# A two-layer hybrid block on one Trainium2 core: the low parts of every second expert tile are formed on GpSimd instead of VectorE

## The chip, the cores and the metric

The program runs on one core of a Trainium2 chip. The metric is the device time of one execution, in microseconds (us). The kernel before was timed in 3 runs: 4148.45, 4151.37 and 4160.85 us, median 4151.37 us. The engines are named as in the profile: PE (TensorE; PEld is its weight load), DVE (VectorE), ACT (ScalarE), POOL (GpSimd), SP (SyncE, which here only issues transfers).

## What is computed

Two layers (`DEPTH = 2`) of a hybrid mixer, a cross-attention to a memory and a feed-forward of 16384 experts, each followed by a layer norm, for 512 tokens of width 1024 in float32. The change lies in the feed-forward:

```python
def peer_ffn(x, w_pq, sub_keys, expert_u, expert_v):
    ...
    scores = jnp.einsum('bshcd,hcnd->bshcn', q, sub_keys)
    top_v, top_i = lax.top_k(scores, PEER_TOPK)
    ...
    best_v, best_pos = lax.top_k(cand, PEER_TOPK)
    gate = jax.nn.softmax(best_v, axis=-1)
    ...
    def block(args):
        xt, it, gt = args
        h = jax.nn.gelu(jnp.einsum('ted,td->te', expert_u[it], xt))
        return jnp.einsum('te,ted->td', gt * h, expert_v[it])
```

## The kernel before

All weights pass through PE as tiles of 128x1024 float32 (512 KB). A tile is used as the sum of two float16 parts, high and low, so that each product takes three float16 matmuls (L116 to L118). A ring of `RING = 4` places holds the tiles: `wf[k]` the float32 tile, `wh[k]` and `wl[k]` its parts. One tile goes through these hands: SP loads it into `wf[k]` (`load_tile`, L80); ACT writes the high part, 256 times the weight rounded to float16, as soon as PE is done with the place's last tile (`split_high`, L85, its instruction on L89); DVE writes the low part, 256 times the weight less the high part (`split_low`, L92, its instruction on L95); PE waits for that (`wait_tile`). One semaphore, `split_done`, counts the low parts of all places in order.

The **U stage** of `experts` (from L1290) multiplies every expert's row of `peer_u` with tokens 128 to 511 and applies the gelu: 128 slots a layer, one tile each, 32 rounds of the ring. Slot j does this:

- PE projects tile j (24 matmuls of 384 columns) into one of two banks.
- ACT, in `hidden(j)`, applies the gelu (L1486), then writes the high part of tile j + 4 into the place that tile j has left, and issues the transfer of the result to memory.
- DVE, in `slot(j)`, writes the low part of tile j + 4 (L95).

DVE does the routing in the same slots, in an order written out by hand. A layer begins with 16 slots that choose the experts of the first 128 tokens. Three **sections** of 28 slots follow, each for 128 more tokens (slots 16 to 43, 44 to 71, 72 to 99): 12 slots of `select` (top-16 searches: L1583 to L1587 and the sum L1618), 4 slots that turn places into indices (`picked`, L1595 to L1597), 4 plain slots, and 8 slots of `chunk` (L1659 to L1663: one-hot matrices in float16, two chunks a slot, which PE multiplies on L1426 and L1427). Slots 100 to 127 hold none of this. The experts of tokens 0 to 127 are not in these products: POOL gathers their 128 rows of `peer_u` one by one (an indirect transfer, L1556, into a ring of `GR = 4` rows), and DVE takes the dot product of each (`dots(j)`, L1607), about one in each slot from 20 to 99 and 42 in the last 28 slots. A row is gathered when the dot product four rows before it is done.

The order within a slot on DVE is `slot(j)`, the routing, `dots(j)` in `select`; `chunk`, `slot(j)`, `dots(j)` in the chunk slots. When the last dot product is done, SP goes on loading tiles for the V stage, which multiplies with `peer_v` (L1444 to L1446) and is the second half of `experts`.

```python
        def slot(j):
            split_low(m, dve, R_0 + R_PQ + 1 + j // RING, j % RING)
...
            for j in spread_slots(tt):
                step.restart()
                for n in range((j - spread_slots(tt).start) * CPH, (j - spread_slots(tt).start + 1) * CPH):
                    chunk(tt, n)
                slot(j)
                dots(j)
```

Of the kernel before, what the change touches and what calls it, by code (L numbers as in the profile page):

```python
# [10 lines left out]
ACT = mybir.ActivationFunctionType  # L11
# [66 lines left out]


def load_tile(m, sp, src, r, k):  # L80
    sp.wait_ge(m.split_done, r * RING + k + 1)
    sp.dma_start(m.wf[:, k, :], src).then_inc(m.loaded[k], 16)


def split_high(m, act, r, k, slot=None):  # L85
    slot = k if slot is None else slot
    act.wait_ge(m.loaded[k], r * 16 + 16)
    act.wait_ge(m.tile_used, r * RING + k + 1)
    m.nc.scalar.activation(m.wh[:, slot, :], m.wf[:, k, :], ACT.Copy, scale=WS).then_inc(m.high_done, 1)  # L89


def split_low(m, dve, r, k, slot=None):  # L92
    slot = k if slot is None else slot
    dve.wait_ge(m.high_done, r * RING + k + 1)
    m.nc.vector.scalar_tensor_tensor(m.wl[:, slot, :], m.wf[:, k, :], WS, m.wh[:, slot, :],  # L95
                                     ALU.mult, ALU.subtract).then_inc(m.split_done, 1)

# [5 lines left out]


def wait_tile(m, pe, r, k):
    pe.wait_ge(m.split_done, r * RING + k + 1 + RING)


def project(m, out, slot, xh, xl, n, order=range(KT), part=slice(0, KT)):
# [195 lines left out]
def setup(nc, m, a):  # L307
# [4 lines left out]
    with nc.Block() as block:  # L312
# [30 lines left out]
        @block.vector  # L343
        def _(dve):
            step = Steps(dve, m.dve_step)
            dve.sem_inc(m.split_done, RING)
# [94 lines left out]
def mixer(nc, m, a, layer):  # L441
# [445 lines left out]

    def vector(dve):
        step = Steps(dve, m.dve_step)
        dve.sem_inc(m.split_done, 2 * RING)  # L890
# [184 lines left out]
def memory(nc, m, a, layer):  # L1075
# [11 lines left out]
    def sync(sp):  # L1087
        for n in range(T_MQ, T_PQ):
            load_tile(m, sp, a.proj[layer, n], n // RING, n % RING)
        for n in range(T_PQ, T_PQ + SKIPPED):  # L1090
            sp.wait_ge(m.split_done, n + 1)
            sp.sem_inc(m.loaded[n % RING], 16)

    def tensor(pe):
# [111 lines left out]
    def vector(dve):  # L1206
# [25 lines left out]
        for f in range(N_MO):  # L1232
            n = T_MO + f
            if f < RING:
# [4 lines left out]
        dve.wait_ge(m.split_done, T_PQ + RING)  # L1239
        dve.sem_inc(m.split_done, SKIPPED)  # L1240
        ln_params(m, dve, m.ln_mem, par)
        for k in range(RING):
            split_low(m, dve, R_0, k)
# [31 lines left out]
def dots_of_slot(j):  # L1275

    early, late, spread_end = R_PICK * RING + 4, 42, EB - R_LAST * RING

    def upto(j):
        if j <= early:  # L1280
            return 0
        if j <= spread_end:
            return (j - early) * (N_SEL - late) // (spread_end - early)
        return N_SEL - late + (j - spread_end) * late // (EB - spread_end)
    return range(upto(j), upto(j + 1))


def experts(nc, m, a, layer):
# [175 lines left out]
    def scalar(act):  # L1464
# [82 lines left out]
        ln_act(m, act, m.ln_ffn, B[1], par)  # L1547

    def gpsimd(pool):
        pool.wait_ge(m.idx_ready, 1)  # L1550
        pool.wait_ge(m.x_saved, 16)
        pool.wait_ge(m.xtok_in, 1)
        for i in range(N_SEL):
            if i >= GR:
                pool.wait_ge(m.dots, i - GR + 1)
            pool.indirect_dma_start(urow[:, i % GR, :], None, a.urows,  # L1556
                                    bass.IndirectOffsetOnAxis(ap=uidx[:, i:i + 1], axis=0))\
                .then_inc(m.u_in[i % GR], 16)
        pool.wait_ge(m.gates_out, 16 * STORES * ST_N)
        rows = a.experts.rearrange("l e p d -> (l e p) d")  # L1560
        for i in range(N_SEL):
            if i >= GR:
                pool.wait_ge(m.added, i - GR + 2)
            pool.indirect_dma_start(vrow[:, i % GR, :], None, rows,  # L1564
                                    bass.IndirectOffsetOnAxis(ap=vidx[:, i:i + 1], axis=0))\
                .then_inc(m.v_in[i % GR], 16)
        ln_pool(m, pool, m.ln_ffn, par)

    def vector(dve):
# [182 lines left out]


INPUTS = "x mem positions freq mask par proj experts urows keys uq ukv glu bz cz".split()
SEMAPHORES = """split_done tile_used high_done params weights s_x s_small s_pool s_ang s_sin evac lat_sq lat_sum
# [13 lines left out]
def program(nc, inputs, out, depth=DEPTH):  # L1769
    with ExitStack() as ctx:  # L1770
        def sb(name, shape, dt=F32):
# [10 lines left out]
        (m.split_done, m.tile_used, m.high_done, m.params, m.weights, m.s_x, m.s_small, m.s_pool,  # L1782
         m.s_ang, m.s_sin, m.evac, m.lat_sq, m.lat_sum, m.lat_done, m.up, m.rot, m.rot_done,
         m.ssm_exp, m.ssm_args, m.ssm_trig, m.table, m.ssm_bu, m.ssm_mul, m.ssm_prod, m.ssm_read,
         m.ssm_y, m.sb_z, m.sb_sp, m.sb_t, m.sb_w, m.sb_wm, m.sb_o, m.sb_y, m.mla_sc, m.mla_nm, m.mla_e,
# [6 lines left out]
         m.gw_used, m.multiplied, m.prod_high, m.prod_done, m.out_done, m.xtok_turned, m.xtok_in, m.idx_ready,  # L1792
         m.dots, m.dots_gelu, m.added, m.x_saved, m.x_back, m.second_hot) = sems
        m.loaded = [ctx.enter_context(nc.semaphore(f"loaded{k}")) for k in range(RING)]
        m.g_out = [ctx.enter_context(nc.semaphore(f"g_out{k}")) for k in range(2)]
        m.gw_in = [ctx.enter_context(nc.semaphore(f"gw_in{k}")) for k in range(RING)]
        norms = []
# [8 lines left out]
        nums = [s.num for s in [*sems, *m.loaded, *m.g_out, *m.gw_in, *(s for _, own in norms for s in own)]]  # L1806
        m.sem_first, m.sem_last = min(nums), max(nums)
        assert m.sem_last - m.sem_first + 1 == len(nums)

# [145 lines left out]
```

## Time and profile before

| | |
|---|---|
| median of 3 runs | 4151.37 us |
| the profiled execution | 4151.34 us, of which the span of its instructions is 4149.6 us |
| PE busy | 3540.8 us, 85% of the span |
| DVE busy | 3029.3 us, 73% |
| ACT busy | 1480.0 us, 36% |
| POOL busy | 1198.2 us, 29% |
| low parts on DVE (L95), all stages | 656, 803.1 us |
| U stage of the first layer | about 784 to 1545 us of the span |
| V stage of the first layer | about 1545 to 2080 us |

A share of busy time is a mean over stages that have different limits. So the page comes first, to see which engine is busy in which part of the span, and then the views of the U stage alone: the engines' busy time by stretch, what each engine waits for there, and the instructions in order of time. In the listings by line, a row gives the line, the engine, the operation, out<-in, shapes and count, then the busy time (us) and the mean of one (ns), then the engine's idle time before these instructions and what ended it. In the order of time, a row gives start and duration (us); the bracket is the idle time before it and what ended that. SPq and ACTq are the instructions that issue transfers.

### The profile page before, as it was taken

To read this page: it belongs to the slowest core of one execution; us is meant where nothing else is said; L and a number is where in the kernel's file an instruction comes from. 1 tells how busy PE (TensorE), PEld (TensorE's weight loads), DVE (VectorE), ACT (ScalarE), POOL (GpSimd) and SP (SyncE) were. 2 spreads that over 40 slices of the span, in tenths; PEclk is the share of its full clock that TensorE was granted. 3 is DMA by queue.
4 is the path that set the end of the run, shared out by engine and by line. 5 is a ranking of instruction groups with operands and counts; after the bars stand their busy time and mean duration, and the time that the engine had idled before them with its cause. 6 is when DMAs were issued, how large, how long until landed. Compare 5 with 4: busy or idle time off the path is not lost. (4 is left out here: it accounts for less than half of the span.)

```text
span 4149.6 us, 58841 instructions
## 1 busy us (share of the span) xinstructions
PE 3540.8 (85%) x19870; PEld 2009.7 (48%) x19870; DVE 3029.3 (73%) x5056; ACT 1480.0 (36%) x1972; POOL 1198.2 (29%) x1248
## 2 busy tenths in 40 slices
PE   6887988977786889999987889889687868899997
PEld 3433643544453555666543336435353535566664
DVE  4666533599899768888856665336999996788887
ACT  3323432324352533333343134233252534333333
POOL 0761000012222244444317700000122222444443
PEclk9877999988898999999988789999898989999998
DMA  4000312345867799999740003123467778999995
GB/s 155 26 1 0 122 51 91 112 159 204 268 222 259 265 378 372 370 369 370 265 129 11 0 12 126 46 92 118 172 208 263 255 249 285 380 380 368 372 368 203
DMA packets 385862, 840.01 MB, mean 202 GB/s; under 512 B 32576, under 2 KB 231232, under 8 KB 384960
## 3 DMA queue, kind: packets, MB, share of 16 engines
q1 hardware_dynamic: 175488, 463.91, 31.2%
q0 software_dynamic: 73728, 268.47, 17.8%
q10 hardware_dynamic: 136512, 106.06, 7.7%
q8 instruction: 58, 0.95, 0.1%
q14 instruction: 76, 0.62, 0.1%
HBM read 731.36 MB, written 106.95 MB: 202 GB/s over the span
## 5 line engine op out<-in xcount | busy, mean ns | idle before, releaser
L116 PE MATMUL ps<-xh,wh 128*128 128x384 f16 (+1 forms) x2880 | 1017.0, 353 | 334.5 <-ACT work L1486 170.0
L95 DVE SCALAR_TENSOR_TENSOR wl<-wf,wh 128x1024 f16<-128x1024 f32 x656 | 803.1, 1226 | 452.6 <-ACT wh L89 433.3
L117 PE MATMUL ps<-xl,wh 128*128 128x384 f16 (+1 forms) x2880 | 1014.8, 352 | 0.0
L118 PE MATMUL ps<-xh,wl 128*128 128x384 f16 (+1 forms) x2880 | 1012.4, 352 | 0.0
L89 ACT ACTIVATE wh<-wf 128x1024 f16<-128x1024 f32 x656 | 690.0, 1052 | 785.4 <-PE ps L1446 600.4
L1556 POOL DMA_INDIRECT xT<-urows,small x256 | 368.0, 1438 | 1349.8 <-DVE xT L1607 935.6
L1444 PE MATMUL ps<-work,wh 128*128 128x384 f16 x2048 | 669.2, 327 | 22.6 <-DVE work L1699 20.5
L1445 PE MATMUL ps<-work,wh 128*128 128x384 f16 x2048 | 669.3, 327 | 0.0
L1446 PE MATMUL ps<-work,wl 128*128 128x384 f16 x2048 | 669.1, 327 | 0.0
L1564 POOL DMA_INDIRECT work<-experts,small x256 | 460.2, 1798 | 546.0 <-DVE work L1708 536.5
L116 PEld LDWEIGHTS ps<-xh,wh 128*128 128x128 f16 x2880 | 289.9, 101 | 601.2 <-ACT work L1486 183.5
L118 PEld LDWEIGHTS ps<-xh,wl 128*128 128x128 f16 x2880 | 290.2, 101 | 249.3 <-issue 29.8
L117 PEld LDWEIGHTS ps<-xl,wh 128*128 128x128 f16 x2880 | 289.6, 101 | 236.4 <-issue 27.0
L1708 DVE SCALAR_TENSOR_TENSOR work<-work,small 128x1024 f32<-128x1024 f32 x256 | 328.7, 1284 | 97.3 <-DVE work L1699 96.2
L1607 DVE SCALAR_TENSOR_TENSOR xT<-xT,work 128x1024 f32<-128x1024 f32 x256 | 310.3, 1221 | 30.7 <-DMA xT<-urows,small 23.9
L1444 PEld LDWEIGHTS ps<-work,wh 128*128 128x128 f16 x2048 | 200.8, 98 | 156.5 <-issue 22.5
L1446 PEld LDWEIGHTS ps<-work,wl 128*128 128x128 f16 x2048 | 200.8, 98 | 133.2 <-issue 1.3
L1445 PEld LDWEIGHTS ps<-work,wh 128*128 128x128 f16 x2048 | 200.7, 98 | 132.2 <-issue 1.2
L202 POOL TENSOR_SCALAR xT<-xT,small 128x512 f32<-128x512 f32 x24 | 52.0, 2172 | 729.9 <-ACT xh L181 729.9
L1530 ACT ACTIVATE work<-ps 128x1024 f32<-128x1024 f32 x96 | 186.7, 2019 | 36.5 <-PE ps L1427 36.5
L1486 ACT ACTIVATE work<-ps 128x384 f32<-128x384 f32 x128 | 62.9, 492 | 370.9 <-PE ps L118 243.6
L1486 ACT ACTIVATE small<-ps 128x384 f32<-128x384 f32 x128 | 62.9, 491 | 347.7 <-PE ps L118 222.5
(312 smaller groups left out, 4619.0 us busy)
## 6 DMA issues: line engine op xcount, KB each, us to landing
wf<-experts SPq DMA_DIRECT2D x512, 512.0 KB
wf<-proj SPq DMA_DIRECT2D x144, 512.0 KB
gates<-work ACTq DMA_DIRECT2D x48, 1024.0 KB
work<-hid SPq DMA_DIRECT2D x256, 192.0 KB
work<-gates SPq DMA_DIRECT2D x256, 192.0 KB
hid<-work ACTq DMA_DIRECT2D x128, 192.0 KB
hid<-small ACTq DMA_DIRECT2D x128, 192.0 KB
xsave<-xT ACTq DMA_DIRECT2D x2, 2048.0 KB, 6.9
```

The lines of the kernel that those rows point to most:

```text
L89: m.nc.scalar.activation(m.wh[:, slot, :], m.wf[:, k, :], ACT.Copy, scale=WS).then_inc(m.high_done, 1)
L95: m.nc.vector.scalar_tensor_tensor(m.wl[:, slot, :], m.wf[:, k, :], WS, m.wh[:, slot, :], ALU.mult, ALU.subtract).then_inc(m.split_done, 1)
L116: m.nc.tensor.matmul(out, wh[:, k, :], xh[:, k, 0:n], start=(k == order[0]), stop=False)
L117: m.nc.tensor.matmul(out, wh[:, k, :], xl[:, k, 0:n], start=False, stop=False)
L118: last = m.nc.tensor.matmul(out, wl[:, k, :], xh[:, k, 0:n], start=False, stop=(k == order[-1]))
L1444: MM(out, m.wh[:, k, c], ph[:, k, :], start=first, stop=False)
L1445: MM(out, m.wh[:, k, c], pl[:, k, :], start=False, stop=False)
L1446: done = MM(out, m.wl[:, k, c], ph[:, k, :], start=False, stop=last)
L1556: pool.indirect_dma_start(urow[:, i % GR, :], None, a.urows, bass.IndirectOffsetOnAxis(ap=uidx[:, i:i + 1], axis=0))\
L1564: pool.indirect_dma_start(vrow[:, i % GR, :], None, rows, bass.IndirectOffsetOnAxis(ap=vidx[:, i:i + 1], axis=0))\
L1607: STT(row, row, 1.0, xtok, ALU.mult, ALU.mult, accum_out=hd[:, i:i + 1]).then_inc(m.dots, 1)
L1708: STT(acc, row, wd[:, bass.ds(i, 1)], acc, ALU.mult, ALU.add).then_inc(m.added, 1)
```

## The change

In the U stage the tiles of ring places 1 and 3 (the odd slots) get their low parts on POOL. ACT writes the high part of such a tile as before, then scales the float32 tile in place by 256, and only then counts it; POOL subtracts the high part from the scaled tile. That is 64 tiles a layer. The gathers move into a loop over the slots, so that each stands behind the subtractions of the slots up to its own: `rows_of_slot(j)` gives the rows whose gather may follow the dot products of slot j. `split_done` becomes one semaphore for each ring place, since two engines now count. Other stages keep their work and wait for their own place's count.

```diff
 def load_tile(m, sp, src, r, k):
-    sp.wait_ge(m.split_done, r * RING + k + 1)
+    sp.wait_ge(m.split_done[k], r + 1)
...
+def by_pool(k):
+    return k % 2
+
+def split_high_scaled(m, act, r, k):
+    act.wait_ge(m.loaded[k], r * 16 + 16)
+    act.wait_ge(m.tile_used, r * RING + k + 1)
+    m.nc.scalar.activation(m.wh[:, k, :], m.wf[:, k, :], ACT.Copy, scale=WS)
+    m.nc.scalar.activation(m.wf[:, k, :], m.wf[:, k, :], ACT.Copy, scale=WS).then_inc(m.high_done, 1)
+
+def pool_split_low(m, pool, r, k):
+    pool.wait_ge(m.high_done, r * RING + k + 1)
+    m.nc.gpsimd.tensor_tensor(m.wl[:, k, :], m.wf[:, k, :], m.wh[:, k, :], ALU.subtract).then_inc(m.split_done[k], 1)
...
 def wait_tile(m, pe, r, k):
-    pe.wait_ge(m.split_done, r * RING + k + 1 + RING)
+    pe.wait_ge(m.split_done[k], r + 2)
...
+def rows_of_slot(j):
+    def upto(n):
+        return min(N_SEL, dots_of_slot(n - 1).stop + GR) if n > FIRST_ROW else 0
+    return range(upto(j), upto(j + 1))
...
-            split_high(m, act, r + R_0 + 1, k)
+            (split_high_scaled if by_pool(k) else split_high)(m, act, r + R_0 + 1, k)
...
-        for i in range(N_SEL):
-            if i >= GR:
-                pool.wait_ge(m.dots, i - GR + 1)
+        for j in range(EB):
+            if by_pool(j % RING):
+                pool_split_low(m, pool, R_0 + R_PQ + 1 + j // RING, j % RING)
...
+            for i in rows_of_slot(j):
+                if i >= GR:
+                    pool.wait_ge(m.dots, i - GR + 1)
...
         def slot(j):
-            split_low(m, dve, R_0 + R_PQ + 1 + j // RING, j % RING)
+            if not by_pool(j % RING):
+                split_low(m, dve, R_0 + R_PQ + 1 + j // RING, j % RING)
```

POOL at the start of the U stage, before: the mixer's last product (L883), the layer norms' scalings, then all gathers of rows of `peer_u`, then those of `peer_v` for the V stage.

```order
L883 TENSOR_TENSOR xl<-small 128x2x255
L202 TENSOR_SCALAR xT<-xT,small 128x512 x8
L1556 DMA xT<-urows,small 128x1024 x128
L1564 DMA work<-experts,small 128x1024 x128
L202 TENSOR_SCALAR xT<-xT,small 128x512 x4
```

POOL at the same place now; L112 is the subtraction, L1589 the gather.

```order
L218 TENSOR_SCALAR xT<-xT,small 128x512 x8
L112 TENSOR_TENSOR wl<-wf,wh 128x1024 x8
L1589 DMA xT<-urows,small 128x1024 x4
L112 TENSOR_TENSOR wl<-wf,wh 128x1024 x2
L1589 DMA xT<-urows,small 128x1024
L112 TENSOR_TENSOR wl<-wf,wh 128x1024
L1589 DMA xT<-urows,small 128x1024 x2
L112 TENSOR_TENSOR wl<-wf,wh 128x1024
L1589 DMA xT<-urows,small 128x1024 x2
```

The gathers of two slots now stand between two subtractions, and each subtraction stands behind the gathers that wait for the dot products of the slot before.

DVE in an odd chunk slot between its even neighbours, before: eight one-hot products (L1659 to L1663), the low part (L95), the dot product (L1607); L72 sets a semaphore back.

```order
L1662 TENSOR_TENSOR sq<-work,rs 128x1024
L1663 TENSOR_TENSOR sq<-work,rs 128x1024
L95 SCALAR_TENSOR_TENSOR wl<-wf,wh 128x1024
L1607 SCALAR_TENSOR_TENSOR xT,small<-xT,work 128x1024
L72 ISA
L1659 TENSOR_TENSOR work<-iota_rep,rs 128x1024
```

The same place in an odd slot now (L1696 and L1697 were L1662 and L1663, L1641 was L1607, L1693 was L1659):

```order
L1696 TENSOR_TENSOR sq<-work,rs 128x1024
L1697 TENSOR_TENSOR sq<-work,rs 128x1024
L1641 SCALAR_TENSOR_TENSOR xT,small<-xT,work 128x1024
L72 ISA
L1693 TENSOR_TENSOR work<-iota_rep,rs 128x1024
```

The low part is gone from DVE's order in the odd slots; the rest keeps its order. All that is left on DVE here takes two inputs from SBUF.

ACT in an odd slot of the U stage now: gelu, high part (L106), the scaling in place (L107, added), behind both the transfer of the slot's result (L1518), then the next slot's gelu.

```order
L1515 ACTIVATE small<-ps 128x384
L106 ACTIVATE wh<-wf 128x1024
L107 ACTIVATE wf<-wf 128x1024
L1518 DMA hid<-small 128x384
L1515 ACTIVATE work<-ps 128x384
```

Nothing else moved on ACT.

## Rows read from the trace of the kernel before

**Rows 1.** Busy time by stretch, first layer: us, busy (x count), clock, DMA, GB/s.

```profile
784.00:871.00 87.00, 69.55 (x410) 40.48 (x409) 74.64 (x228) 28.04 (x39) 0.00 (x0) 0.92 0.39 130
871.00:1056.00 185.00, 143.46 (x949) 88.25 (x948) 170.25 (x372) 74.69 (x79) 41.07 (x29) 0.90 0.57 199
1056.00:1236.00 180.00, 138.01 (x934) 86.32 (x933) 167.63 (x370) 73.88 (x78) 44.51 (x30) 0.90 0.73 247
1236.00:1418.00 182.00, 138.89 (x932) 86.22 (x931) 168.50 (x366) 73.98 (x78) 46.51 (x31) 0.90 0.72 243
1418.00:1482.00 64.00, 49.81 (x269) 27.34 (x268) 30.73 (x43) 15.76 (x23) 18.91 (x16) 0.89 1.05 369
1482.00:1545.00 63.00, 63.00 (x390) 37.94 (x388) 49.44 (x70) 24.40 (x35) 37.05 (x26) 1.00 1.01 387
```

**Rows 2.** What PE waited for, 784 to 1545 us: total, times, longest.

```profile
PE ps L116 <- ACT work L1486: 85.7, 13, 16.4
PE ps L1426 <- DVE sq L1663: 37.0, 27, 7.1
PE ps L116 <- DVE wl L95: 23.9, 10, 4.5
```

**Rows 3.** Order of time on ACT at the end of a search.

```profile
1132.98 0.31 ACT L1512 ACTIVATE rs<-rs 128x128 f32<-128x128 f32 x1 [20.96 <-DVE rs L1624]
```

**Rows 4.** Order of time on DVE in two chunk slots.

```profile
1191.48 1.22 DVE L95 SCALAR_TENSOR_TENSOR wl<-wf,wh 128x1024 f16<-128x1024 f32 x1
1192.61 1.22 DVE L1607 SCALAR_TENSOR_TENSOR xT<-xT,work 128x1024 f32<-128x1024 f32 x1
...
1198.58 1.21 DVE L95 SCALAR_TENSOR_TENSOR wl<-wf,wh 128x1024 f16<-128x1024 f32 x1
```

**Rows 5.** Order of time on POOL, mixer of the second layer: subtractions of two SBUF operands.

```profile
2297.52 0.79 POOL L880 TENSOR_TENSOR xl<-small 128x128 f32<-128x128 f32 x1
2299.54 0.46 POOL L883 TENSOR_TENSOR xl<-small 128x128 f32<-128x128 f32 x1
2303.17 0.73 POOL L880 TENSOR_TENSOR xl<-small 128x256 f32<-128x256 f32 x1
2310.08 1.26 POOL L880 TENSOR_TENSOR xl<-small 128x510 f32<-128x510 f32 x1
2312.41 1.04 POOL L882 TENSOR_TENSOR small<-xl 128x510 f32<-128x510 f32 x1
```

**Rows 6.** Order of time on DVE beside them.

```profile
2297.91 0.94 DVE L937 TENSOR_TENSOR work<-sq 128x512 f32<-128x512 f32 x1
2312.73 1.21 DVE L934 TENSOR_TENSOR sq<-ps,xh 128x1024 f32<-128x1024 f32 x1
2315.27 0.68 DVE L937 TENSOR_TENSOR work<-sq 128x512 f32<-128x512 f32 x1
```

**Rows 7.** The same pair of lines earlier, POOL at 128x256, then DVE.

```profile
2217.35 1.05 POOL L880 TENSOR_TENSOR xl<-small 128x256 f32<-128x256 f32 x1
2217.74 1.21 DVE L937 TENSOR_TENSOR work<-sq 128x512 f32<-128x512 f32 x1
```

**Rows 8.** A search slot in order of time on DVE and POOL.

```profile
1078.50 1.22 DVE L95 SCALAR_TENSOR_TENSOR wl<-wf,wh 128x1024 f16<-128x1024 f32 x1
1081.34 0.42 DVE L1618 TENSOR_TENSOR small<-small 128x256 f32<-128x256 f32 x1
1078.85 1.69 POOL L1556 DMA_INDIRECT xT<-urows,small  x1 [2.20 <-DVE xT L1607]
```

**Rows 9.** Two groups of the page and the listing by line: POOL's scalings, ACT's squares.

```profile
L202 POOL TENSOR_SCALAR xT<-xT,small 128x512 f32<-128x512 f32 x24 | 52.0, 2172 | 729.9 <-ACT xh L181 729.9
L167 ACT ACTIVATE sq<-xT 128x1024 f32<-128x1024 f32 x24 | 25.3, 1054 | 46.1 <-DVE xT L217 32.4 <-PE ps L152 13.4
```

**Rows 10.** POOL's gathers by line, 1482 to 1545 us.

```profile
L1556 POOL DMA_INDIRECT xT<-urows,small x23 | 34.5, 1500 | 27.9 <-DVE xT L1607 26.0 <-issue 1.9
```

**Rows 11.** What PE waited for, 1536 to 1600 us.

```profile
PE ps L1444 <- DVE work L1699: 11.7, 1, 11.7
```

More of the change, by code:

```diff
@@ L95, in split_low @@
     m.nc.vector.scalar_tensor_tensor(m.wl[:, slot, :], m.wf[:, k, :], WS, m.wh[:, slot, :],
-                                     ALU.mult, ALU.subtract).then_inc(m.split_done, 1)
+                                     ALU.mult, ALU.subtract).then_inc(m.split_done[k], 1)
+def by_pool(k):
[8 more added lines that the diff above has]
+    m.nc.gpsimd.tensor_tensor(m.wl[:, k, :], m.wf[:, k, :], m.wh[:, k, :], ALU.subtract).then_inc(m.split_done[k], 1)
 def prefetched_sp(m, sp):
@@ L345, in _ @@
             step = Steps(dve, m.dve_step)
-            dve.sem_inc(m.split_done, RING)
+            for k in range(RING):
+                dve.sem_inc(m.split_done[k], 1)
             dve.sem_inc(m.tile_used, RING)
@@ L889, in vector @@
         step = Steps(dve, m.dve_step)
-        dve.sem_inc(m.split_done, 2 * RING)
+        for k in range(RING):
+            dve.sem_inc(m.split_done[k], 2)
         for n in range(N_IN):
@@ L1090, in sync @@
         for n in range(T_PQ, T_PQ + SKIPPED):
-            sp.wait_ge(m.split_done, n + 1)
+            sp.wait_ge(m.split_done[n % RING], n // RING + 1)
             sp.sem_inc(m.loaded[n % RING], 16)
@@ L1238, in vector @@
                 .then_inc(m.ln_mem.res_added, 1)
-        dve.wait_ge(m.split_done, T_PQ + RING)
-        dve.sem_inc(m.split_done, SKIPPED)
+        for n in range(T_PQ, T_PQ + SKIPPED):
+            dve.wait_ge(m.split_done[n % RING], n // RING + 1)
+            dve.sem_inc(m.split_done[n % RING], 1)
         ln_params(m, dve, m.ln_mem, par)
@@ L1284, in upto @@
         return N_SEL - late + (j - spread_end) * late // (EB - spread_end)
+    return range(upto(j), upto(j + 1))
+FIRST_ROW = R_PICK * RING
+def rows_of_slot(j):
+    def upto(n):
+        return min(N_SEL, dots_of_slot(n - 1).stop + GR) if n > FIRST_ROW else 0
     return range(upto(j), upto(j + 1))
@@ L1549, in gpsimd @@
     def gpsimd(pool):
-        pool.wait_ge(m.idx_ready, 1)
-        pool.wait_ge(m.x_saved, 16)
-        pool.wait_ge(m.xtok_in, 1)
-        for i in range(N_SEL):
-            if i >= GR:
-                pool.wait_ge(m.dots, i - GR + 1)
-            pool.indirect_dma_start(urow[:, i % GR, :], None, a.urows,
-                                    bass.IndirectOffsetOnAxis(ap=uidx[:, i:i + 1], axis=0))\
-                .then_inc(m.u_in[i % GR], 16)
+        for j in range(EB):
+            if by_pool(j % RING):
+                pool_split_low(m, pool, R_0 + R_PQ + 1 + j // RING, j % RING)
+            if j == FIRST_ROW:
+                pool.wait_ge(m.idx_ready, 1)
+                pool.wait_ge(m.x_saved, 16)
+                pool.wait_ge(m.xtok_in, 1)
+            for i in rows_of_slot(j):
+                if i >= GR:
+                    pool.wait_ge(m.dots, i - GR + 1)
+                pool.indirect_dma_start(urow[:, i % GR, :], None, a.urows,
+                                        bass.IndirectOffsetOnAxis(ap=uidx[:, i:i + 1], axis=0))\
+                    .then_inc(m.u_in[i % GR], 16)
         pool.wait_ge(m.gates_out, 16 * STORES * ST_N)
@@ L1754 @@
 INPUTS = "x mem positions freq mask par proj experts urows keys uq ukv glu bz cz".split()
-SEMAPHORES = """split_done tile_used high_done params weights s_x s_small s_pool s_ang s_sin evac lat_sq lat_sum
+SEMAPHORES = """tile_used high_done params weights s_x s_small s_pool s_ang s_sin evac lat_sq lat_sum
 lat_done up rot rot_done ssm_exp ssm_args ssm_trig table ssm_bu ssm_mul ssm_prod ssm_read
@@ L1781, in program @@
         sems = [ctx.enter_context(nc.semaphore(name)) for name in SEMAPHORES]
-        (m.split_done, m.tile_used, m.high_done, m.params, m.weights, m.s_x, m.s_small, m.s_pool,
+        (m.tile_used, m.high_done, m.params, m.weights, m.s_x, m.s_small, m.s_pool,
          m.s_ang, m.s_sin, m.evac, m.lat_sq, m.lat_sum, m.lat_done, m.up, m.rot, m.rot_done,
@@ L1794, in program @@
         m.loaded = [ctx.enter_context(nc.semaphore(f"loaded{k}")) for k in range(RING)]
+        m.split_done = [ctx.enter_context(nc.semaphore(f"split_done{k}")) for k in range(RING)]
         m.g_out = [ctx.enter_context(nc.semaphore(f"g_out{k}")) for k in range(2)]
@@ L1805, in program @@
         m.ln_mix, m.ln_mem, m.ln_ffn = (n for n, _ in norms)
-        nums = [s.num for s in [*sems, *m.loaded, *m.g_out, *m.gw_in, *(s for _, own in norms for s in own)]]
+        nums = [s.num for s in [*sems, *m.loaded, *m.split_done, *m.g_out, *m.gw_in, *(s for _, own in norms for s in own)]]
         m.sem_first, m.sem_last = min(nums), max(nums)
```

## The prediction

> **What bounds the kernel now.** The page says that DVE is 73% busy and PE 85%, which decides nothing; the stretches of the U stage do. I read them first [rows 1]: in the 28-slot sections (185, 180 and 182 us) DVE is busy 170.25, 167.63 and 168.50 us, 92% and more, and PE 138 to 143 us. After slot 100, DVE is busy 30.73 of 64 us and the DMA engines are full (share 1.05); in the last 63 us PE has no idle time. Then the waits of PE [rows 2]: 37.0 us for one-hot products (L1663), 23.9 us for low parts, and 85.7 us for ACT's gelu. The last looks like ACT, but ACT itself waited 20.96 us for L1624, the end of DVE's search [rows 3]: ACT takes its work in order, so a late search holds up the gelu behind it. So from slot 2 to slot 100 the chain runs through DVE, and a microsecond of DVE there is nearly one of the program. In slots 100 to 112 it is ACT's transfers, and at the end the gathers: after the last dot product SP loads the next tiles, and PE stands 11.7 us waiting for the product behind them [rows 11].
>
> **What DVE is relieved of.** A low part takes 1.22 us, but the next instruction issues 1.13 us after it (1191.48 to 1192.61) [rows 4]; I count 1.13. In a section 14 tiles leave DVE. The one in the last chunk slot lies before a wait of DVE for PE, so 13 count: 13 x 1.13 = 14.7 us.
>
> **What POOL's subtraction takes.** POOL has no 128x1024 subtraction in the trace. The nearest rows are L880 and L883, two whole SBUF operands: 0.46 us for 128 columns, 0.73 for 256, 1.26 for 510, undisturbed [rows 5]. From the last two, 2.09 ns a column: 1.26 + 514 x 2.09 ns = 2.33 us. I take that. Bounds: twice the 1.04 us of L882 at 510 columns is 2.1 us [rows 5]; twice the mean of L202, 2.172 us for 512 columns, is 4.3 us [rows 9]. No row has a float16 operand on POOL.
>
> **What it takes from DVE.** The mixer shows both engines at once. L937, two SBUF inputs, takes 0.68 us alone, and 0.94 us when POOL's 128-column L880 stood waiting as it issued (0.79 us instead of 0.46) [rows 5, 6]; beside a 256-column L880 (1.05 instead of 0.73) it takes 1.21 us [rows 5, 7]. L934, with one input from PSUM, keeps 1.21 us beside POOL's L882 (1.04) [rows 5, 6]. So the engines take turns at something that a DVE instruction with two SBUF inputs needs: POOL waits for the one under way, then DVE's next waits 0.26 us for 128 columns and 0.53 for 256. At 2.05 ns a column, 1024 columns cost DVE **2.1 us** a turn, if its next instruction has two SBUF inputs. Below, the price is 0 (no row has the float16 products or the dot products beside POOL arithmetic); above, it is 4.3 us, the upper bound of the subtraction.
>
> The Trainium skill, "SBUF — State Buffer", section "Who interferes with whom", says this as a rule: a DVE instruction with two SBUF inputs contends with a GpSimd instruction that reads SBUF, and the later one blocks until the other ends. By that rule the price would be the whole 2.33 us, and the sum below would grow by about 17 us; the rows show 0.53 us where the whole instruction would be 0.73, so the rows decide. The rule names no data type, and no row here tests float16.
>
> **Where the turn falls, by section.** POOL now does slot j's subtraction behind the gather that waits for the dot product of slot j - 1: that gather starts 0.35 us after it and takes 1.69 us [rows 8], so POOL asks 2.1 us after the dot product.
> - Search slots, 6 odd. A top-16 of 128 takes 1.7 us (from 1.13 us behind the 1078.50 to 1081.34) [rows 8], on one input each. With one odd search (2 slots) the sum L1618 has just passed and a 256-column search of one input follows: nothing lost. With an even one (2 slots) the dot product stands there: 2.1 us. With two searches (2 slots) L1618 comes at 3.4 us and waits till 4.25: 0.85 us. Together 5.9 us.
> - Index slots, 2 odd: in the first the small products come 0.5 us after the turn, 1.6 us; in the second a dot product, 2.1 us.
> - Plain slots, 2 odd: dot products and low parts, two inputs each, 2 x 2.1 = 4.2 us.
> - Chunk slots, 4 odd: ACT counts the tile while DVE is in the dot product, and the next one-hot product waits, 2.1 us; the last falls into DVE's wait for PE. 3 x 2.1 = 6.3 us.
>
> That is 20.1 us against 14.7: **+5.4 us a section**. The plain slots' gathers stand nearly end to end on POOL; I add 1 us of the 4.7 us (two of 2.33) by which two subtractions delay them (bounds 0 and 4.7). Three sections: **+19 us** a layer.
>
> **The first 16 slots** have no gathers. Eight tiles leave DVE (9.0 us). Six subtractions fall anywhere into a search, where two-input work is rare; I take half a turn each (6.3 us), and a whole one (4.2 us) for the two index slots. DVE also no longer waits for ACT in slot 1, about 1 us. Sum **0**, between -10 and +8 us.
>
> **ACT.** The scaling in place, 128x1024 float32 to float32, is taken as L167, 1.054 us [rows 9] (from below nothing, the wait beside it; from above 2 us). ACT's idle time covers it, 185 less 75 us in a section [rows 1]. It is uncovered in slots 100 to 112: 6 x 1.05 = 6.3 us stands before the transfers that ACT issues there. But those slots are bound by the DMA engines [rows 1]: I take **+1.5 us**, of 0 to 6.3.
>
> **The last 16 slots.** POOL has three gathers a pair of slots, 1.50 us and 0.3 us to issue each [rows 10], then the subtraction and about 0.6 us for its turn: 5.4 + 2.33 + 0.6 = 8.3 us against 7.8 of PE (two slots of 3.9, 16 of which make the last 63 us [rows 1]). Eight pairs: 4 us late; DVE's last dot product no longer stands behind the last low part (1.13 us). **+3 us**, between -2 and +10, and it reaches PE through the wait of 11.7 us [rows 11].
>
> **Without a cost:** one count for each ring place, since every place's low parts still come in order. An odd tile is ready some 3 us later than now; PE uses it three tiles on (3 x 3.9 us), and before slot 100 PE waits for DVE anyway.
>
> **The sum.** 19 + 0 + 1.5 + 3 = 23.5 us a layer, 47 us for two: 4151.3 + 47 = **4198 us**, from the profiled execution's own 4151.34 us, which is the median of the runs (4151.37).
>
> **Rivals.**
> - *No turn on this work* (faster). POOL's reads hold nothing up, or find DVE between its instructions. A section gives 14.7 us, less 1 for the gathers; three make 41; the first slots 10; the end costs 4.5: 46 us a layer, 4151 - 93 = 4058 us. For it: nothing shows the float16 one-hot products or the dot products queueing. Against it: L937 did, twice, by an amount that grows with the columns [rows 6, 7]. A layer's sum is about 38 times the price of a turn less 55.6 us (11 turns a section and 5 in the first slots), so the sign turns at 1.5 us.
> - *Float16 products don't queue* (no change). Then the chunk slots' 6.3 us a section fall away, 38 us in all: 4160 us; with a turn also shorter, about 4125.
> - *POOL as the bound* (slower still). At 4.3 us a turn the same sum is 38 x 4.3 - 55.6 = 108 us a layer, and the last eight pairs are 2 us later each, 16 us: +248 us, 4399 us. For it: L202's mean. Against it: that mean holds waits of its own; L880 is the same operation.
> - *The change does nothing*: the routing on DVE would have to be hidden. DVE's 92% speaks against it; I give it no share of its own.
>
> **Chances.** Forecast (4163 to 4250 us) 0.58; float16 free or turns short 0.18, of which 0.12 within 0.3% (12 us, about what these measurements tell from no change) and 0.06 faster; no turn 0.16; POOL as the bound 0.08. Faster 0.06 + 0.16 = 0.22, same 0.12, slower 0.58 + 0.08 = 0.66. The range 4100 to 4265 us holds the forecast and the float16 case and the near edges of the other two, about 0.8; the forecast's own range is 4163 to 4250.
>
> **What would show it.** Right: L1641 and L1693 to L1697, the dot products and one-hot products, lengthened by about 2 us behind POOL's L112, in three or four of a section's 64 one-hot products; L112 over 2.33 us where it waits its turn; a pair of chunk slots near 15.2 us instead of 14.2 (two of the 7.1 us between the low parts [rows 4]); the search instructions unchanged; sections of 186 to 192 us. Wrong: these at 1.22 and 0.68 us beside L112 and sections near 167 us (no turn); L112 at 4 us and POOL without idle time (POOL as the bound); a last stretch that grows by more than 10 us (the gathers).

## The result, and the profile after

The changed kernel takes 4186.14 us (median of 4 runs, 4185.26 to 4189.83); the kernel before, on the same chip, 4152.84 us. The ratio is 1.008, with a 95% interval of 1.0062 to 1.0097: about 33 us slower, where 47 were forecast. The profiled execution has a span of 4188.1 us, 38.5 more than that of before.

The first part of the page, after (engine, busy us, share, instructions):

```profile
PE 3552.3 (85%) x19870; PEld 2013.7 (48%) x19870; DVE 3019.1 (72%) x4928; ACT 1600.1 (38%) x2100; POOL 1454.1 (35%) x1376
```

128 low parts left DVE, which at 1.22 us each is 156 us of its work, and yet its busy time fell by 10 us only, from 3029.3. The same stretches as in [rows 1], first layer, after:

```profile
781.00:862.00 81.00, 68.43 (x411) 40.49 (x410) 68.88 (x219) 35.71 (x47) 18.68 (x8) 0.92 0.41 139
862.00:1052.00 190.00, 144.84 (x946) 89.17 (x945) 172.41 (x357) 87.69 (x93) 67.93 (x43) 0.88 0.57 193
1052.00:1239.00 187.00, 140.98 (x936) 87.01 (x934) 170.35 (x358) 87.34 (x92) 70.51 (x44) 0.90 0.70 238
1239.00:1426.00 187.00, 140.50 (x932) 86.43 (x931) 171.46 (x352) 87.06 (x92) 73.09 (x45) 0.91 0.70 234
1426.00:1492.00 66.00, 49.12 (x275) 27.32 (x273) 27.01 (x40) 21.34 (x28) 31.77 (x21) 0.92 1.06 371
1492.00:1554.00 62.00, 61.30 (x378) 36.69 (x375) 42.23 (x56) 31.57 (x42) 48.19 (x32) 1.00 1.01 376
```

The three sections have 12 to 15 fewer DVE instructions and DVE is busier: 172.41, 170.35 and 171.46 us against 170.25, 167.63 and 168.50. Each section is 5 to 7 us longer. The first 16 slots went the other way, 81 us against 87. The rows of the listing by line (with shapes apart) show what makes DVE busier:

```profile
L1641 DVE SCALAR_TENSOR_TENSOR xT<-xT,work 128x1024 f32<-128x1024 f32 x256 | 352.1, 1390 | 84.1 <-DMA xT<-urows,small 78.6 <-DVE work L1733 0.6
...
L112 POOL TENSOR_TENSOR wl<-wf,wh 128x1024 f16<-128x1024 f32 x128 | 289.4, 2261 | 473.6 <-ACT wf L107 472.2
...
L107 ACT ACTIVATE wf<-wf 128x1024 f32<-128x1024 f32 x128 | 134.2, 1048 | 0.0
...
L1693 DVE TENSOR_TENSOR work<-iota_rep,rs 128x1024 f16<-128x1024 f16 x96 | 98.0, 1021 | 0.6 <-PE ps L1456 0.6
...
L1652 DVE TENSOR_TENSOR small<-small 128x256 f32<-128x256 f32 x64 | 43.4, 678 | 2.2
```

A dot product (L1641) takes 1390 ns in the mean instead of 1.22 us [rows 4], a one-hot product (L1693) 1021 instead of 683 (the kernel without subtractions, below), the search's sum (L1652) 678 instead of 420 [rows 8]. And DVE now waits 78.6 us for gathered rows. In order of time, DVE and POOL in a pair of chunk slots, after:

```profile
1192.93 1.21 DVE L95 SCALAR_TENSOR_TENSOR wl<-wf,wh 128x1024 f16<-128x1024 f32 x1
...
1200.69 2.55 POOL L112 TENSOR_TENSOR wl<-wf,wh 128x1024 f16<-128x1024 f32 x1 [3.98 <-ACT wf L107]
...
1201.17 2.62 DVE L1693 TENSOR_TENSOR work<-iota_rep,rs 128x1024 f16<-128x1024 f16 x1
...
1203.71 0.68 DVE L1694 TENSOR_TENSOR work<-iota_two,rs 128x1024 f16<-128x1024 f16 x1
...
1207.93 1.21 DVE L95 SCALAR_TENSOR_TENSOR wl<-wf,wh 128x1024 f16<-128x1024 f32 x1
```

POOL asks while DVE is in a dot product (it ends at 1201.17), works until 1203.24, and DVE's next product lasts 2.62 us instead of 0.68. From one low part to the next it is 15.0 us, where two slots took 14.2 [rows 4].

To see where the time went I take the times between the gelus (L1486, now L1515) of the slots, each slot from its gelu to the next, sum them by kind of slot over both layers, and compare the two traces. "DVE held" is what DVE's instructions in these slots last beyond the median of the same instruction before; "predicted" are the prediction's own terms, doubled or times six.

| slots (both layers) | growth predicted | growth measured | DVE held, predicted | DVE held, measured | DVE's waits for rows, before / after |
|---|---|---|---|---|---|
| first 16 | 0 | -12.3 | 21.0 | 9.4 | 0 / 0 |
| searches (72) | -5.3 | +2.4 | 35.4 | 39.2 | 0 / 0 |
| index slots (24) | +8.6 | +1.2 | 22.2 | 6.9 | 0 / 0 |
| plain slots (24) | +17.6 | +22.5 | 25.2 | 15.1 | 0 / 24.3 |
| chunk slots (48) | +17.5 | +10.9 | 37.8 | 46.4 | 3.9 / 4.4 |
| 100 to 127 | +3 | +6.0 | none | 17.9, of which 3.8 behind the gelu of slot 127 | 20.1 / 50.0 |
| V stage and the rest, from slot 127 | +6 | +10.8 | none | not taken | not taken |

With 3.0 us gained ahead of the first slot that makes +38.5. A stage that no kernel here changes differs by up to 10 us from one profile to the next (the start of the U stage lies between 776 and 787 us), so a single figure of a few us proves nothing. DVE's work also stands late in these slots: the dot product that the program has in slot 58 runs in slot 61 by this count, so neighbouring kinds of slots share each other's growth. Where that matters, below, I take bounds at DVE's own instructions instead.

### The profile page after: what moved, and what is told of

Read it like the earlier page. It is cut to its first block, busy times and chain, and to the rows that moved or that the text cites. A ratio compares the mean times of both kernels' runs of the same rounds, so it can differ in the third digit from the quotient of the medians.

```text
span 4188.1 us, 58158 instructions
## 1 busy us (share of the span) xinstructions
PE 3552.3 (85%) x19870; PEld 2013.7 (48%) x19870; DVE 3019.1 (72%) x4928; ACT 1600.1 (38%) x2100; POOL 1454.1 (35%) x1376
## 4 chain that ended last, share of the span: by engine, by line
PE 27%; DVE 14%; issue 4%; ACT 2%; DMA 2%; POOL 1%; ACTq 0%; DVEq 0%; SPq 0%
PE ps L1473 4%; PE ps L1475 4%; PE ps L1474 4%; PE ps L132 3%; PE ps L133 3%; PE ps L134 3%; DVE xT L1641 1%; DMA xT<-urows,small 1%; DVE work L1693 1%; DVE wl L95 1%; DVE small L1620 1%; DVE small L1617 1%; PE ps L572 1%; PE ps L582 1%; DVE small L1619 1%
## 5 line engine op out<-in xcount | busy, mean ns | idle before, releaser
L95 DVE SCALAR_TENSOR_TENSOR wl<-wf,wh 128x1024 f16<-128x1024 f32 x528 | 659.2, 1250 | 448.7 <-ACT wh L89 432.1
L89 ACT ACTIVATE wh<-wf 128x1024 f16<-128x1024 f32 x528 | 555.7, 1053 | 792.2 <-PE ps L1475 603.9
L1589 POOL DMA_INDIRECT xT<-urows,small x256 | 335.3, 1310 | 661.9 <-DVE xT L1641 615.3
L112 POOL TENSOR_TENSOR wl<-wf,wh 128x1024 f16<-128x1024 f32 x128 | 289.4, 2261 | 473.6 <-ACT wf L107 472.2
L1641 DVE SCALAR_TENSOR_TENSOR xT<-xT,work 128x1024 f32<-128x1024 f32 x256 | 352.1, 1390 | 84.1 <-DMA xT<-urows,small 78.6
L1515 ACT ACTIVATE small<-ps 128x384 f32<-128x384 f32 x128 | 62.8, 490 | 398.4 <-PE ps L134 261.2
## 6 DMA issues: line engine op xcount, KB each, us to landing
gates<-work ACTq DMA_DIRECT2D x48, 1024.0 KB, 11.1
```

The source lines that it names most:

```text
L1589: pool.indirect_dma_start(urow[:, i % GR, :], None, a.urows, bass.IndirectOffsetOnAxis(ap=uidx[:, i:i + 1], axis=0))\
L1641: STT(row, row, 1.0, xtok, ALU.mult, ALU.mult, accum_out=hd[:, i:i + 1]).then_inc(m.dots, 1)
```

## The experiments

All ratios are to the kernel before, run beside it on the same chip; "us" behind a ratio is the ratio times 4152.84 us, which is also the scale of the times in the expectations (the medians differ from it by the chip). The growth by kind of slot, as in the table above, is in a table at the end of this section.

**The counts and the loop alone.** POOL subtracts nothing; the count for each place and the loop around the gathers stay.

```diff
-    return k % 2
+    return False
```

> Every low part stays on DVE and every tile keeps the old high part; only the count for each ring place and the loop of gathers over the slots are in. Theory (turns on SBUF reads, and gathers queued behind the subtractions): neither is present, so 4153 us, within 0.3% of before. Rival (the counts by place, or the new loop on POOL, cost something themselves): up to the whole of the 33 us, 4186 us.

Measured: 4142.49 us, ratio 0.9993 (0.9979 to 1.0007). No cost there.

**No subtraction.** POOL only counts, ACT still scales: the low part of the odd tiles is left out.

```diff
-    m.nc.gpsimd.tensor_tensor(m.wl[:, k, :], m.wf[:, k, :], m.wh[:, k, :], ALU.subtract).then_inc(m.split_done[k], 1)
+    pool.sem_inc(m.split_done[k], 1)
```

> POOL counts an odd tile without subtracting, so the low part of every second expert tile is left out of the U stage; ACT still scales in place. Theory: DVE keeps its relief and loses the turns (124 us lengthened in the changed kernel's trace) and the waits for gathers (24 us instead of 79), so about 4060 us, the price worked out for no turn. Rival (ACT's second pass, or tiles that come late, give the loss): stays above 4140 us.

Measured: 4074.41 us, ratio 0.9839 (0.9821 to 0.9857), -67 us, where some 93 were expected. No DVE instruction is lengthened. So POOL's subtractions make 100 us of difference, and what the scaling on ACT costs still leaves 67 us of gain. In the listing by line of this kernel the one-hot and dot products have their old means:

```profile
L1641 DVE SCALAR_TENSOR_TENSOR xT<-xT,work 128x1024 f32<-128x1024 f32 x256 | 309.8, 1222 | 65.5 <-DMA xT<-urows,small 59.8 <-DVE work L1733 0.6
...
L1693 DVE TENSOR_TENSOR work<-iota_rep,rs 128x1024 f16<-128x1024 f16 x96 | 65.6, 683 | 0.0
```

The 59.8 us for gathered rows (23.9 before) are the likeliest reason that it is not the full 93, and say what comes next where DVE is quicker: the gathers, each of which waits for the dot product four rows before.

**Both.** DVE writes all low parts again, and POOL the odd ones once more behind it.

```diff
-            if not by_pool(j % RING):
-                split_low(m, dve, R_0 + R_PQ + 1 + j // RING, j % RING)
+            r, k = R_0 + R_PQ + 1 + j // RING, j % RING
+            if by_pool(k):
+                dve.wait_ge(m.high_done, r * RING + k + 1)
+                STT(m.wl[:, k, :], m.wf[:, k, :], 1.0, m.wh[:, k, :], ALU.mult, ALU.subtract).then_inc(m.low_twice, 1)
+            else:
+                split_low(m, dve, r, k)
...
+                pool.wait_ge(m.low_twice, j // 2 + 1)
```

> DVE subtracts every tile as before, and POOL subtracts the odd ones once more: cost without relief. Theory: the changed kernel plus the relief, 13 x 1.13 us a section and about 10 us in the first slots, 108 us for both layers: about 4290 us. Rival (the relief was hidden, DVE is not the chain): near 4186 us.

Measured: 4332.44 us, ratio 1.0462 (1.0442 to 1.0481), +192 us, which is 159 more than the change, where 108 were expected. That is 1.24 us for each of the 128 low parts given back to DVE (the profiles, 142 us apart, give 1.11), but it is not the price of a low part. In this kernel DVE too waits for ACT's scaled tile, which in the change only POOL does:

```profile
L1637 DVE SCALAR_TENSOR_TENSOR wl<-wf,wh 128x1024 f16<-128x1024 f32 x128 | 156.4, 1222 | 108.3 <-ACT wf L107 107.4
```

Of these 107.4 us, 60.8 lie in the chunk slots, which grow by 75.9 us over the change for 24 low parts; slots 100 to 127 grow by 2.1 us for 28. So the rival, a hidden relief, falls, since the searches too grow, by 35.8 us for 36 low parts; but what a low part costs is better read from the kernels with chosen slots.

**One input.** POOL writes a scaled copy with `tensor_scalar`, one tensor operand; the subtraction of the high part is left out.

```diff
-    m.nc.gpsimd.tensor_tensor(m.wl[:, k, :], m.wf[:, k, :], m.wh[:, k, :], ALU.subtract).then_inc(m.split_done[k], 1)
+    m.nc.gpsimd.tensor_scalar(m.wl[:, k, :], m.wf[:, k, :], 2.0 ** -12, None, ALU.mult).then_inc(m.split_done[k], 1)
```

> POOL writes the odd tiles' second part from the scaled tile alone, one SBUF input instead of two (the low part of those tiles is left out). Theory: POOL holds what it holds for half as many reads, 0.85 us a turn after the 0.42 us that a 512-column scaling cost a DVE instruction in the mixer, so the 124 us of lengthening falls to about 50 and the time to 4110 to 4140 us. Rival (it is POOL's time per instruction, not its operands): a turn as long as POOL's instruction lasts, and 4170 us or more where that lasts 2 us.

Measured: 4126.59 us, ratio 0.996 (0.9944 to 0.9975), -17 us. In order of time on DVE and POOL, the same place as above:

```profile
1188.79 3.17 POOL L112 TENSOR_SCALAR wl<-wf 128x1024 f16<-128x1024 f32 x1 [3.99 <-ACT wf L107]
...
1189.26 1.51 DVE L1693 TENSOR_TENSOR work<-iota_rep,rs 128x1024 f16<-128x1024 f16 x1
1190.70 0.68 DVE L1694 TENSOR_TENSOR work<-iota_two,rs 128x1024 f16<-128x1024 f16 x1
```

POOL's instruction is longer (2946 ns in the mean against 2261), but DVE's product is held 0.83 us instead of 1.94, and ends 1.2 us before POOL does. So the price of a turn is not how long POOL is at work; it went down with an operand. (The instruction is another one too; that the operand is the cause is not shown.) And the plain slots still grew by 18.8 us, with 4.7 us of DVE held by their subtractions: that growth has another cause than turns. DVE's waits for rows there came to 31.8 us, against 24.3 in the change, with the longer instruction in POOL's queue.

**Which slots.** The rest puts the subtraction on POOL in chosen slots alone. `by_pool` is called with the slot, and each kernel has its own set (an offset is a slot's place in its section of 28):

```diff
-def by_pool(k):
-    return k % 2
+def by_pool(j):
+    return ...
```

*Odd slots 1 to 11 only* (`j % 2 and j < 12`):

> POOL subtracts only in the odd slots 1 to 11 of a layer, where no gathers stand and DVE searches. The changed kernel's slots 0 to 12 are 5.4 us shorter than before in each layer. Theory: that remains, and nothing else: 4142 us. Rival (the early gain is only moved to a later wait): 4153 us.

Measured: 4135.43 us, ratio 0.9958 (0.9944 to 0.9973), -17 us.

*Eight search slots* (offsets 1, 2, 4, 5, 7, 8, 10, 11 of the first slots and of each section, none from slot 100 on):

> POOL subtracts in eight of the twelve search slots of every set of tokens, 1, 2, 4, 5, 7, 8, 10 and 11, and nowhere else: those in which a search of 256 columns, or a second search, follows the turn. Theory: nothing lost in four of them, 0.85 us in the other four, 9.0 us saved: 5.6 us a section and 6 in the first slots, 46 us in all: about 4107 us. Rival (a turn lands on the next dot product or sum whatever the slot): 8 x (2.1 - 1.13) us a section, slower than before, 4190 us or more.

Measured: 4119.29 us, ratio 0.9926 (0.991 to 0.9942), -31 us, where 46 were expected. Here DVE's sum L1652 is caught 28 times, 1.56 us each in the mean, more than was expected. In the sections' searches DVE is held 37.3 us and the slots are 16.6 us shorter: 53.9 us of relief for 48 low parts, 1.12 us each (1.13 forecast). In order of time on DVE and POOL, at the end of a search:

```profile
1076.47 0.30 DVE L1619 MAX8 small<-small 128x8 f32<-128x128 f32 x1
...
1076.82 2.14 POOL L112 TENSOR_TENSOR wl<-wf,wh 128x1024 f16<-128x1024 f32 x1
...
1076.88 0.29 DVE L1620 FIND_INDEX8 small<-small 128x8 uint32<-128x128 f32 x1
1077.20 2.04 DVE L1652 TENSOR_TENSOR small<-small 128x256 f32<-128x256 f32 x1
```

FIND_INDEX8 at 1076.88 runs beside POOL in no more than its usual time; the sum of two inputs at 1077.20 waits for POOL's end (1078.96).

*Without plain slots and the last* (the odd slots, without offsets 17 and 19 and without slots from 100 on):

> The change without the two plain slots of each section and without slots 100 to 127, where POOL's gathers stand close. Theory (gathers queued behind subtractions there make the loss): those stretches grew by 1.3 to 5.8 us a section and by some 7 us behind slot 100, so about 4186 - 2 x (3 x 3.5 + 7) = 4151 us. Rival (the turns alone): 4186 - 6 x 2 x 0.97 = 4174 us or more.

Measured: 4170.89 us, ratio 1.0049 (1.0035 to 1.0063), +20 us. The theory missed, and the time alone (4173 us) is the rival's 4174. But the plain slots grew all the same (+27.2 us) with no subtraction of their own; 12.7 us of waits for rows stayed there, and 11.5 us of DVE held by the subtraction of the second index slot.

This trace also shows a turn that the prediction's rule leaves out. In slots 0 to 15 a subtraction meets a cast, which reads one operand; it takes 0.22 us alone. On POOL and DVE:

```profile
853.16 2.13 POOL L112 TENSOR_TENSOR wl<-wf,wh 128x1024 f16<-128x1024 f32 x1 [6.67 <-ACT wf L107]
853.28 2.09 DVE L1626 CAST rs<-rs 128x128 f32<-128x128 uint32 x1
```

It happens five times in three of the kernels here: twice in this one (the other takes 2.17 us), once without the chunk slots' subtractions (2.18 us), and twice beside the one-operand instruction (1.05 and 1.06 us). So one operand does not make every DVE instruction free.

*Without the chunk slots* (offsets from 20 on left to DVE):

> The change without the chunk slots, whose one-hot products took 1.94 us longer behind a subtraction. Theory: each of their 24 subtractions of three per section costs 1.94 - 1.13 = 0.8 us net, so 4186 - 15 = 4171 us. Rival (the chunk slots are set by PE, their lengthening hidden): 4186 us.

Measured: 4175.8 us, ratio 1.0057 (1.0041 to 1.0074), +24 us, 9 less than the change, where 15 were expected. The chunk slots are back where they were (-1.5 us).

*Without the index slots* (offsets 13 and 15, and slots 13 and 15, left to DVE):

> The change without the subtractions of the two odd index slots (offsets 13 and 15 of a section, and slots 13 and 15): those low parts are DVE's again. Theory: the plain slots grew (by 22 us in six sections) because these two subtractions stand on GpSimd ahead of the plain slots' gathers, which reach DVE late; without them the four plain slots take 20 to 23 us as before and the kernel about 4163 us. Rival, by turns alone: one turn of 1.9 us against two low parts of 1.13 us, so nothing changes: 4186 us. Second rival: the plain slots' own subtractions delay the gathers just as much; then half of the growth stays, about 4175 us.

Measured: 4170.12 us, ratio 1.0056 (1.0037 to 1.0074), +23 us. The plain slots' growth is gone, +0.6 us, with their own subtractions in place. POOL in order of time, at the end of the index slots and in the plain slots, after:

```profile
1155.87 1.69 POOL L1589 DMA_INDIRECT xT<-urows,small  x1 [7.68 <-DVE xT L1641]
1157.58 2.28 POOL L112 TENSOR_TENSOR wl<-wf,wh 128x1024 f16<-128x1024 f32 x1
1160.02 1.77 POOL L1589 DMA_INDIRECT xT<-urows,small  x1 [0.15 <-issue]
1162.09 1.96 POOL L1589 DMA_INDIRECT xT<-urows,small  x1 [0.30 <-DVE xT L1641]
1164.35 0.95 POOL L1589 DMA_INDIRECT xT<-urows,small  x1 [0.30 <-issue]
1165.33 2.14 POOL L112 TENSOR_TENSOR wl<-wf,wh 128x1024 f16<-128x1024 f32 x1
```

and in the kernel without the index slots' subtractions:

```profile
1155.96 1.69 POOL L1589 DMA_INDIRECT xT<-urows,small  x1 [8.58 <-DVE xT L1641]
1158.24 1.69 POOL L1589 DMA_INDIRECT xT<-urows,small  x1 [0.59 <-DVE xT L1641]
1160.24 1.97 POOL L1589 DMA_INDIRECT xT<-urows,small  x1 [0.30 <-issue]
1162.51 1.14 POOL L1589 DMA_INDIRECT xT<-urows,small  x1 [0.30 <-issue]
```

DVE finishes three dot products in a row at 1154 to 1158, POOL could gather three rows end to end, and the subtraction of the last index slot stands in the middle. What DVE has of it, in order of time, after:

```profile
1157.81 3.13 DVE L95 SCALAR_TENSOR_TENSOR wl<-wf,wh 128x1024 f16<-128x1024 f32 x1
...
1168.49 1.23 DVE L1641 SCALAR_TENSOR_TENSOR xT<-xT,work 128x1024 f32<-128x1024 f32 x1 [4.12 <-DMA xT<-urows,small]
```

First a turn (3.13 us instead of 1.21), then 4.12 us without the row for the next dot product; there are 24.3 us of such waits in the plain slots of both layers (and 4.4 in the chunk slots, by the bounds at the gelus), none before, and 3.1 here. In every section the same row is late, by 4.0 to 5.2 us. Its gather is issued 3.3 to 4.4 us after its place is free, 0.3 to 1.1 us in the kernel without the index slots' subtractions, and 4.0 to 5.2 in the one-operand kernel, where POOL's instruction is longer. The row then also lands later, 6.6 to 6.9 us after the issue ended, against 3.2 to 4.8; why is not shown.

The kernel did not come to the 4163 us that I had expected: 1.0056 is 4176 us, the second rival's 4175. The time alone does not decide between them, the plain slots do. The missing part stands in the row of the chunk slots (+18.8 us, +10.9 in the change), and is mostly a matter of the bounds. With bounds at DVE's own instructions (the end of the second reduction L1630, the first one-hot product L1693), the plain slots of the six sections take 88.0 us before, 102.4 in the change and 86.8 here, and the chunk slots 367.5, 386.3 and 388.2. So the index slots' subtractions cost the plain slots 15.6 us and not 22, and the chunk slots are 1.9 us longer than in the change.

*Without index and plain slots* (offsets 13, 15, 17 and 19, and slots 13 and 15, left to DVE):

> The change without the subtractions of index slots and plain slots (offsets 13, 15, 17, 19 of a section, slots 13 and 15). Theory: nothing of GpSimd's stands ahead of the plain slots' gathers then, and the plain slots take 20 to 23 us as before: 22 us less than the change and 2 us for turns, about 4162 us. Rival (the growth comes from the chunk or search slots' subtractions): the plain slots stay at 24 to 27 us and the kernel above 4180 us.

Measured: 4151.93 us, ratio 1.0018 (1.0007 to 1.003), +7.5 us; 1.0022 would be the 4162 us expected. The plain slots are at -2.9 us.

*The free slots* (odd slots 1 to 11, and offsets 2, 5, 8 and 11 of each section):

> Subtractions on GpSimd in slots 1, 3, 5, 7, 9, 11 and in offsets 2, 5, 8, 11 of each section's search slots alone, those in which the trace of the version with eight search slots shows no DVE instruction lengthened (or one in three, by 0.8 us). Theory (relief less turns): 4 x 1.13 us in six sections is 27 us, the first slots 11 us: 38 us below the kernel before, about 4114 us, under the 4119 us of the version with eight search slots. Rival: with other neighbours the turns fall on L1652 again, 4 x (1.6 - 1.13) more in a section: then about the kernel before less 11 us for the first slots, 4142 us.

Measured: 4108.69 us, ratio **0.9906** (0.9889 to 0.9924), -39 us where 38 were expected. This kernel beats both, with 36 subtractions instead of 128. The parts came out a little below: the searches gave 20.0 us of 27 in the table below, with 6.5 us of DVE held, which makes 1.10 us of relief for each of their 24 low parts. In its listing by line the turns are all but gone:

```profile
L1641 DVE SCALAR_TENSOR_TENSOR xT<-xT,work 128x1024 f32<-128x1024 f32 x256 | 309.5, 1220 | 8.3 <-DMA xT<-urows,small 3.0 <-DVE work L1733 0.6
...
L112 POOL TENSOR_TENSOR wl<-wf,wh 128x1024 f16<-128x1024 f32 x36 | 77.0, 2139 | 283.6 <-ACT wf L107 283.1
...
L1652 DVE TENSOR_TENSOR small<-small 128x256 f32<-128x256 f32 x64 | 33.7, 526 | 2.2
```

The growth against before by kind of slot, both layers, us, from one profile each, slots bounded by the gelus (the start of the U stage, -10.7 to -0.3, is left out):

| kernel | first 16 | searches | index | plain | chunk | 100 to 127 | from slot 127 on |
|---|---|---|---|---|---|---|---|
| counts and loop alone | -1.2 | +1.2 | +2.4 | -5.9 | +0.5 | +5.3 | +0.4 |
| the change | -12.3 | +2.4 | +1.2 | +22.5 | +10.9 | +6.0 | +10.8 |
| no subtraction | -14.5 | -44.1 | -0.4 | -20.9 | +9.1 | +0.2 | -6.8 |
| both | +5.5 | +38.2 | -1.5 | +37.4 | +86.8 | +8.1 | +14.4 |
| one input | -14.5 | -28.6 | +0.8 | +18.8 | -13.0 | +6.4 | +2.1 |
| odd slots 1 to 11 | -10.1 | +0.1 | -0.5 | +2.2 | -2.1 | +3.5 | -3.8 |
| eight search slots | -9.7 | -16.6 | -1.3 | +2.5 | -3.8 | +2.4 | -5.2 |
| not plain, not last | -10.2 | +1.4 | -1.5 | +27.2 | +4.5 | +6.3 | -1.6 |
| not chunk | -11.1 | +1.8 | 0.0 | +25.6 | -1.5 | +3.2 | +9.5 |
| not index | -10.1 | -0.9 | +0.5 | +0.6 | +18.8 | +3.8 | +9.8 |
| not index, not plain | -11.2 | +0.1 | +1.2 | -2.9 | +6.6 | +4.2 | +10.8 |
| free slots | -11.2 | -20.0 | +1.2 | -3.2 | +0.8 | +4.7 | -0.5 |

## Why the prediction held, and where its terms did not

**The mechanism: right**, and 4186 us lies in the forecast's own range (4163 to 4250). DVE bounds slots 2 to 100; what it is relieved of counts (1.10 and 1.12 us a low part in the kernels with free slots and with eight search slots, 1.13 forecast); and POOL's subtraction makes DVE's next instruction of two SBUF inputs wait, as the mixer's rows had shown [rows 6, 7]. Without subtractions the kernel is 67 us faster than before, with them 33 slower: the rival without a turn put the relief at 93 us, and had not the mechanism. POOL as the bound fell too, with a subtraction of 2.14 us.

**The price of a turn: 1.94 us, not 2.1**, for a one-hot product (other places 0.3 to 2.7 us), and POOL's subtraction takes 2.13 to 2.14 us undisturbed, where 2.33 were extrapolated from float32 rows. The float16 one-hot products, which no row had shown, queue like the others: 24 of them, four a section. Three stand behind the chunk slots' own subtractions, as the sum took, and one behind the last plain slot's. The Trainium skill, "SBUF — State Buffer", section "Who interferes with whom", has the later of the two blocked until the other ends. For the subtraction that is nearly so, 1.94 of 2.14 us; for the one-operand instruction it is not, since the product ends 1.2 us before it. The price from the rows of the mixer (2.1) was the nearer of the two.

**The sections: the sum right by luck.** Forecast were +38.4 us for six sections; they came to +37.0, or +33.5 with bounds at DVE's own instructions. The turns, put down to the slot whose subtraction makes them, were 39.2 us in the searches (35.4 forecast), 18.0 in the index slots (22.2), 11.5 in the plain slots (25.2) and 38.7 in the chunk slots (37.8). In the searches the places came out as forecast (two odd searches free, two dot products held 1.6 to 2.5 us, two sums held 1.62), but the sums cost 1.62 where 0.85 was taken. In the index slots the small product L1676 was held 1.4 us (1.6 forecast). The first plain slot's subtraction costs no turn at all: it runs from 1165.33 to 1167.47, while DVE stands without its row until 1168.49. In the kernel without the index slots' subtractions the row is there, and the same subtraction costs 2.15 us in each section. In the chunk slots DVE's wait for ACT (7.7 us before) went as well, which the sum had not counted, but the searches have 4.7 us more of it. So turns that were forecast and did not come paid for waits that were not forecast.

**The step that failed by size: "I add 1 us of the 4.7 us by which two subtractions delay the gathers".** The waits for rows in the plain slots are 24.3 us in six sections, 4.05 each, and 28.6 with bounds at DVE's own instructions: about the upper bound that the text had kept for the range. And it named the wrong two subtractions: with the plain slots' own taken out the growth stays, with the index slots' taken out it goes. Gathers and subtractions share POOL's queue, and what stands ahead of a run of gathers is paid for in waits; the plain slots' own stand behind the gathers that matter.

**The first 16 slots: 0 forecast, -12.3 us measured.** Half a turn was taken for each of six subtractions in the searches, 12.6 us in both layers; the trace has 3.0. Four of the six meet nothing of two inputs. The estimate had a remark that spoke for less ("two-input work is rare") and did not use it.

**ACT: not settled.** The scaling takes 1048 ns (1.054 taken). Slots 100 to 127 grew by 6.0 us, but by 5.3 in the kernel that neither scales nor subtracts; its term of 3 us is within what profiles differ by.

**The end: right in kind.** The stretch from slot 127 on grows by 9.5 to 14.4 us in the five kernels in which POOL subtracts in the last slots, and by -6.8 to +2.1 us in the others, the one-operand kernel among them. In the first layer the last gather starts 2.6 us behind the gelu of slot 127, where it started 1.2 us ahead of it: 3.8 us late, 4 forecast. In the second layer it is 2.4 us later than before. PE's waits for the V stage grow by 2.5 us in the first layer, from 11.7 us [rows 11] to 10.4 and 3.77, and by 4.0 in the second, from 8.7 to 12.7, where 3 a layer were forecast. In the second layer it is the wait that the prediction named; in the first it is one ahead of it, which it had not named. In order of time on POOL, DVE and PE, after:

```profile
1553.77 2.27 POOL L112 TENSOR_TENSOR wl<-wf,wh 128x1024 f16<-128x1024 f32 x1
...
1553.98 2.47 DVE L1728 TENSOR_TENSOR work<-work 128x384 f32<-128x384 f32 x1
...
1557.07 0.32 PE L1473 MATMUL ps<-work,wh 128*128 128x384 f16 x1 [3.77 <-DVE work L1733]
```

The last subtraction holds the V stage's first product with the gates (0.55 us alone), and PE stands 3.77 us for the instruction behind it.

**What PE waits for**, first layer after, answers to [rows 2]:

```profile
PE ps L132 <- ACT work L1515: 60.2, 10, 12.6
PE ps L132 <- POOL wl L112: 57.3, 16, 6.8
PE ps L1455 <- DVE sq L1697: 37.3, 29, 6.3
...
PE ps L132 <- DVE wl L95: 3.6, 4, 1.1
```

The 57.3 us for POOL's low parts look like a bound by POOL; POOL itself waited for ACT's count (472.2 us over the program in the group of L112), ACT for DVE's search ([rows 3] before; 81.9 us in four waits of the first layer after). One chain of waits has one more engine in it.

## What to carry to other kernels

Work moved from VectorE to GpSimd is paid for by the VectorE instruction that stands next when GpSimd asks: here 1.94 us for a product of two SBUF operands, about as much for a cast of one, and nothing for the search instructions. So move it slot by slot: list which instructions are lengthened, keep the places where none is (36 subtractions gave -39 us, all 128 gave +33), and look in GpSimd's own queue for transfers that would come to stand behind it.

## What was not expected of the hardware

- A GpSimd instruction with one tensor operand lasted longer than the subtraction of two (2946 ns against 2261 in the mean) and yet held VectorE's product only 0.83 us.
- The search instructions (MAX8, FIND_INDEX8) ran beside GpSimd in their usual 0.29 to 0.30 us, while a sum of 256 columns right behind them waited 1.62 us. A cast of one operand was not spared: 2.1 us instead of 0.22.
- GpSimd's subtraction with a float16 operand took 2.14 us for 1024 columns, 2.09 ns a column; the float32 rows of the mixer [rows 5] had made it 2.33.
